# Shared row buffers, fused one-hot and share, and twenty v rows moved to TensorE in a streaming encoder step

**Profile.** The page is one execution under the profiler, slowest core; times in us unless marked ns, Lnnn a source line. Parts: engine busy times, 40 slices in busy tenths (PEclk is TensorE's granted clock), DMA queues, the critical chain, the costliest instruction groups (busy, mean ns, idle before and its releaser), DMA issues. The chain is left out here.

```text
span 2010.7 us, 22983 instructions
## 1 busy us (share of the span) xinstructions
PE 1665.9 (83%) x7298; PEld 1095.3 (54%) x7298; DVE 1516.7 (75%) x3202; ACT 600.3 (30%) x2064; POOL 1076.4 (54%) x943
## 2 busy tenths in 40 slices
PE   8999789999968865699663757779999999999990
PEld 7595446664537634388342456764456656565440
DVE  2379865666856799757959567679699998998667
ACT  1332552224611023010112015541045534452000
POOL 3037676556754344432535544337557776767542
PEclk9999899999988987795767785558999999999995
DMA  8899999999989997799877895438999999999994
GB/s 296 297 343 384 394 392 409 409 409 411 365 308 355 409 339 253 249 401 359 290 256 249 286 410 193 132 111 329 409 409 380 379 399 409 349 356 392 409 411 181
DMA packets 192351, 679.72 MB, mean 338 GB/s; under 512 B 22656, under 2 KB 27560, under 8 KB 192104
## 3 DMA queue, kind: packets, MB, share of 16 engines
q0 software_dynamic: 129856, 471.52, 62.2%
q1 hardware_dynamic: 62376, 206.75, 26.9%
HBM read 671.02 MB, written 7.75 MB: 338 GB/s over the span
## 5 line engine op out<-in xcount | busy, mean ns | idle before, releaser
L1968 POOL DMA_INDIRECT ubuf<-in_peer_u,idx x576 | 686.4, 1192 | 665.9 <-DVE hid_d L1844 308.6
L1844 DVE CUSTOM_DVE_ANT_0 ubuf<-ubuf,x 128x1024 f32<-128x1024 f32 x426 | 515.7, 1222 | 155.2 <-DMA ubuf<-in_peer_u,idx 151.6
L1968 POOL DMA_INDIRECT vbuf<-in_peer_v,idx x320 | 372.3, 1163 | 191.0 <-issue 76.1
L1147 PE MATMUL mixer<-wring,big 128*128 128x512 f32 x856 | 392.8, 613 | 0.0
L1147 PEld LDWEIGHTS mixer<-wring,big 128*128 128x128 f32 x856 | 164.0, 196 | 193.1 <-issue 193.1
L1457 ACT ACTIVATE bias<-bias 128x37 f32<-128x37 f32 (+1 forms) x768 | 190.4, 320 | 234.7 <-DVE bias L1920 234.3
L1085 PE MATMUL acc<-vbuf,diag 128*128 128x512 f32 x416 | 199.8, 614 | 25.0 <-DMA vbuf<-in_peer_v,idx 24.4
L1857 DVE SCALAR_TENSOR_TENSOR stage<-vbuf,coef,stage 128x1024 f32<-128x1024 f32 x128 | 164.2, 1283 | 16.1 <-DMA vbuf<-in_peer_v,idx 15.7
L1069 PE MATMUL mixer<-stage,wring 128*128 128x128 f32 x1280 | 162.7, 287 | 14.3 <-DMA wring<-in_w_pq 10.2
L1069 PEld LDWEIGHTS mixer<-stage,wring 128*128 128x128 f32 x1280 | 156.2, 201 | 25.7 <-DMA wring<-in_w_pq 10.6
L800 PE MATMUL mixer<-big,wring 128*128 128x128 f32 (+1 forms) x1056 | 150.6, 312 | 14.4 <-DMA wring<-in_w_qk 14.4
(11 more groups left out here) (298 smaller groups left out, 2180.8 us busy)
## 6 DMA issues: line engine op xcount, KB each, us to landing
wring<-in_peer_v SPq DMA_DIRECT2D x107, 512.0 KB, 6.8
wring<-in_w_pq SPq DMA_DIRECT2D x80, 512.0 KB, 8.2
wring<-in_w_qk SPq DMA_DIRECT2D x66, 512.0 KB, 8.6
wring<-in_w_out SPq DMA_DIRECT2D x40, 512.0 KB, 7.0
wring<-in_w_v SPq DMA_DIRECT2D x25, 512.0 KB, 8.8
stage<-in_peer_v SPq DMA_DIRECT2D x21, 512.0 KB
ubuf<-in_peer_u,idx POOLq DMA_INDIRECT x576, 8.5
vbuf<-in_peer_v,idx POOLq DMA_INDIRECT x320, 9.4
```

What stands on the lines that cost most here:

```text
L1147: last = pe.matmul(acc_d[q][hf], big[:, home * DBLK + q * P:home * DBLK + (q + 1) * P], w[:, hf * 512:(hf + 1) * 512], start=False, stop=n ...
L1844: nc.vector.tensor_tensor_reduce(out=u, in0=u, in1=x, scale=1.0, scalar=0.0, op0=ALU.mult, op1=ALU.add, accum_out=h).then_inc(u_used, 1)
L1968: pool.indirect_dma_start(buf, None, a[table], bass.IndirectOffsetOnAxis(ap=idx[p][:, at:at + 1], axis=0)).then_inc(landed_, 16)
```

**Starting point.**

- median of 3 runs (lowest to highest): 2009.09 us (2004.04 to 2011.17)
- the profiled execution: 2012.72 us, span 2010.7 us
- PE busy: 1665.9 us (83%)
- DVE busy: 1516.7 us (75%)
- ACT busy: 600.3 us (30%)
- POOL busy: 1076.4 us (54%)
- DMA moved: 679.72 MB, mean 338 GB/s
- mean granted TensorE clock: 0.865

**Task.**

```python
def block(xs):                                   # 128 tokens
    q = (xs @ w_pq).reshape(PEER_BLOCK, PEER_HEADS, 2, PEER_QDIM // 2)
    sc = jnp.einsum('thpd,hpnd->thpn', q, sub_keys)
    s, i = lax.top_k(sc, PEER_TOPK)              # 16 of 128 keys, twice
    ...
    eidx = jnp.take_along_axis(cidx, sel, axis=-1)   # 8 heads x 16 = 128 experts of 16384 for each token
    g = jax.nn.softmax(top, axis=-1)
    hid = jnp.einsum('td,thkd->thk', xs, u_tab[eidx])
    a = g * jax.nn.gelu(hid, approximate=False)
    return jnp.einsum('thk,thkd->td', a, v_tab[eidx])
```

**Modification.** The u and v buffers (six each) become one list of twelve: `buffer_plan` gives a job the buffer that comes free first, a u row of a block with v rows only one of the first six, a lone u row any of the twelve. The first twenty v rows of block 3 (slots 384 to 403) go to TensorE, with a merge of `acc` into `y_rows` of their own. VectorE makes `hot_i` already scaled: four TENSOR_SCALARs (equal, then times) of 128 x (54 or 37) in place of one TENSOR_TENSOR of four times the width, and ScalarE's scaling step goes, so the lags of the groups shrink from 3 and 4 to 2 and 3. The first piece uses the two PSUM banks of `mixer` instead of those of `acc`.

```diff
--- before.py
+++ after.py
@@ -137,9 +137,14 @@
     return k if k < SLOTS else k - len(DENSE) * SLOTS
 
 
+MERGE = (SLOTS, NBP * SLOTS - SLOTS + 20)
+
+
 def on_tensor(k):
 
-    return part_of(k) == 0 and k >= 3 and (62 <= k < 122 or k % 3 != 2)
+    if part_of(k) == 0:
+        return k >= 3 and (62 <= k < 122 or k % 3 != 2)
+    return MERGE[1] - 20 <= k < MERGE[1]
 
 
 ROWS = [k for k in range(JSLOTS) if has_row(k)]
@@ -159,8 +164,23 @@
     return plan
 
 
-U_PLAN = ring_plan(range(JSLOTS), URING)
-V_PLAN = ring_plan(ROWS, VRING)
+
+
+def buffer_plan():
+
+    plan, free_at, last, had = {}, [0] * (URING + VRING), [None] * (URING + VRING), [0] * (URING + VRING)
+    for j in range(JSLOTS + V_AT):
+        jobs = [("u", j, range(URING) if has_row(j) else range(URING + VRING), U_LAG)] if j < JSLOTS else []
+        if j >= V_AT and has_row(j - V_AT):
+            jobs.append(("v", j - V_AT, range(URING, URING + VRING), V_LAG))
+        for table, k, allowed, lag in jobs:
+            b = min(allowed, key=lambda n: (free_at[n], n))
+            plan[table, k] = (b, last[b], had[b])
+            last[b], had[b], free_at[b] = (table, k), had[b] + 1, k + lag + 1
+    return plan
+
+
+BUFFERS = buffer_plan()
 D_PLAN = ring_plan(range(PE_COUNT[JSLOTS]), DRING)
 
 
@@ -223,7 +243,7 @@
 GROUPS_D = DBLK // TOK
 DRING_T = 6
 HOTS = 3
-S_LAG, G_LAG, OUT_LAG = 1, 3, 4
+G_LAG, OUT_LAG = 2, 3
 ROWS_AT = 56
 
 
@@ -304,8 +324,9 @@
                 ("w", p, W_STEPS) + tuple(w), ("t", p, len(t_plan(p))) + tuple(t)]
     for q, p in enumerate(GATHERED):
         end = float(end_of(p) + V_LAG)
-        if q == 0:
-            out.append(("m", q, 1, end + 1.0, end + 2.0))
+        if q < LAST_Q:
+            merge = MERGE[q] + V_LAG + (1.0 if q == 0 else -0.3)
+            out.append(("m", q, 1, merge, merge + 1.0))
         out.append(("f", q, 1, end + 1.2, end + 2.2))
         rows = 510.0 if q == 0 else end + 4.0
         out.append(("n", q, 2, rows, rows + 3.0))
@@ -423,8 +444,7 @@
         onehot_r = vflat[0:BUCKETS, 0:FLEN]
         relb = vflat[0:BUCKETS, 2 * D:2 * D + 4]
 
-        u_buf = [ubuf[:, n, :] for n in range(URING)]
-        v_buf = [vbuf[:, n, :] for n in range(VRING)]
+        row_buf = [ubuf[:, n, :] for n in range(URING)] + [vbuf[:, n, :] for n in range(VRING)]
         diags = [diag[:, n, :] for n in range(DRING)]
 
         tiles = [wring[:, n, :] for n in range(WRING)] + [stage[:, D:2 * D]]
@@ -489,7 +509,7 @@
 
         x_mid = mixer[:, D:2 * D]
         acc_p = [acc[:, 0:512], acc[:, 512:D]]
-        banks = [acc[:, 0:512], acc[:, 512:D], ps_s[:, D:D + 512], ps_t[:, :]]
+        banks = [ps_s[:, D:D + 512], ps_t[:, :], acc[:, 0:512], acc[:, 512:D]]
         acc_d = [[ps_s[:, 0:512], ps_s[:, 512:D]], [ps_o[:, 0, :], ps_o[:, 1, :]]]
         acc_d2 = [ps_s[:, 0:D], ps_o2]
 
@@ -569,12 +589,10 @@
         pick_done = sem("pick_done")
         idx_done = sem("idx_done")
         held_in = sem("held_in")
-        u_in = [sem(f"u_in{n}") for n in range(URING)]
-        v_in = [sem(f"v_in{n}") for n in range(VRING)]
+        rows_in = [sem(f"rows_in{n}") for n in range(URING + VRING)]
         tile_in = [sem(f"tile_in{n}") for n in range(DRING_T)]
         spread_done = sem("spread_done")
         hot_done = sem("hot_done")
-        hot_scaled = sem("hot_scaled")
         bank_done = sem("bank_done")
         bank_out = sem("bank_out")
         gelu_d = sem("gelu_d")
@@ -1077,13 +1095,16 @@
             for j in range(J_STEPS):
                 v = j - V_LAG
                 if v >= 0 and has_row(v) and on_tensor(v):
-                    n = PE_COUNT[v]
+                    n, q = PE_COUNT[v], GATHERED.index(part_of(v))
+                    first = n == PE_COUNT[part_of(v) * SLOTS]
+                    if first:
+                        wait(pe, acc_read, q)
                     pe.wait_ge(diag_done, n + 1)
-                    b, _, nth = V_PLAN[v]
-                    pe.wait_ge(v_in[b], 16 * (nth + 1))
+                    b, _, nth = BUFFERS["v", v]
+                    pe.wait_ge(rows_in[b], 16 * (nth + 1))
                     for hf in range(2):
                         last = pe.matmul(acc_p[hf], diags[D_PLAN[n][0]],
-                                         v_buf[b][:, hf * 512:(hf + 1) * 512], start=n == 0, stop=n + 1 == PE_COUNT[JSLOTS])
+                                         row_buf[b][:, hf * 512:(hf + 1) * 512], start=first, stop=n + 1 == PE_COUNT[MERGE[q]])
                     last.then_inc(vP_used, 1)
                 yield
 
@@ -1103,13 +1124,14 @@
                 b, before = BANK_PLAN[BANK_AT[u]]
                 if before is not None:
                     pe.wait_ge(bank_out, before + 1)
-                elif b < 2:
-                    pe.wait_ge(acc_read, 1)
+                elif b >= 2:
+                    pe.wait_ge(acc_read, LAST_Q)
                 return banks[b]
 
             def turn(u):
                 if u[1] == 0:
                     pe.wait_ge(max_done, a_end(SMP))
+                    pe.wait_ge(t_out, T_BASE[NB])
                 pe.wait_ge(a_made, u[1] + 1)
                 bank = bank_free(u)
                 for c, src in enumerate((row_d[u[1]][:, 0, :], row_d[u[1]][:, 1, :], hid_d[u[1]][:, :])):
@@ -1118,7 +1140,7 @@
 
             def shares(u):
                 g_, w = G_INDEX[u], CHUNKS[u[1]][1] - CHUNKS[u[1]][0]
-                pe.wait_ge(hot_scaled, g_ + 1)
+                pe.wait_ge(hot_done, g_ + 1)
                 bank = bank_free(u)
                 for t in range(TOK):
                     last = pe.matmul(bank[:, t * w:(t + 1) * w], hot_j[g_ % HOTS][:, t * P:(t + 1) * P],
@@ -1449,14 +1471,6 @@
         def sweep_scalar(act, _):
 
 
-            def scale(u):
-                g_, w = G_INDEX[u], CHUNKS[u[1]][1] - CHUNKS[u[1]][0]
-                act.wait_ge(hot_done, g_ + 1)
-                for t in range(TOK):
-                    cols = hot_i[g_ % HOTS][:, t * w:(t + 1) * w]
-                    last = nc.scalar.activation(cols, cols, ACT.Copy, scale=jig[:, 2, u[2] * TOK + t:u[2] * TOK + t + 1])
-                last.then_inc(hot_scaled, 1)
-
             def shares_out(u, bank):
                 lo, hi = CHUNKS[u[1]]
                 if u[1:] == (0, 0):
@@ -1474,8 +1488,6 @@
                 return last
 
             for s in range(D_STEPS):
-                if S_LAG <= s < len(USERS) + S_LAG and USERS[s - S_LAG][0] == "g":
-                    scale(USERS[s - S_LAG])
                 if s >= OUT_LAG and USERS[s - OUT_LAG] in BANK_AT:
                     u = USERS[s - OUT_LAG]
                     bank = banks[BANK_PLAN[BANK_AT[u]][0]]
@@ -1835,9 +1847,9 @@
                         h = hid[:, s % MARKS:s % MARKS + 1]
                     else:
                         h = hid_d[DENSE.index(p)][:, k - p * SLOTS:k - p * SLOTS + 1]
-                    b, _, nth = U_PLAN[k]
-                    dve.wait_ge(u_in[b], 16 * (nth + 1))
-                    u, x = u_buf[b], x1[p][:, :]
+                    b, _, nth = BUFFERS["u", k]
+                    dve.wait_ge(rows_in[b], 16 * (nth + 1))
+                    u, x = row_buf[b], x1[p][:, :]
                     if k in MID_OF:
                         dve.wait_ge(x_placed, MID_OF[k])
                         x = x_mid
@@ -1852,9 +1864,11 @@
                         dve.wait_ge(acc_made, q + 1)
                     else:
                         dve.wait_ge(vD_used, n)
-                    b, _, nth = V_PLAN[v]
-                    dve.wait_ge(v_in[b], 16 * (nth + 1))
-                    nc.vector.scalar_tensor_tensor(y_rows[q], v_buf[b], coef[:, c:c + 1], y_rows[q], ALU.mult, ALU.add)\
+                    if q == 1:
+                        dve.wait_ge(acc_read, 2)
+                    b, _, nth = BUFFERS["v", v]
+                    dve.wait_ge(rows_in[b], 16 * (nth + 1))
+                    nc.vector.scalar_tensor_tensor(y_rows[q], row_buf[b], coef[:, c:c + 1], y_rows[q], ALU.mult, ALU.add)\
                         .then_inc(vD_used, 1)
                 yield
 
@@ -1871,8 +1885,8 @@
             if q == LAST_Q:
                 dve.wait_ge(joined, 1)
                 y = acc
-            elif q == 0:
-                dve.wait_ge(acc_read, 1)
+            else:
+                dve.wait_ge(acc_read, q + 1)
             for hf in range(2):
                 last = nc.vector.bn_stats(stats2[:, n, hf, :], y[:, hf * 512:(hf + 1) * 512])
             link(last)
@@ -1880,9 +1894,9 @@
             yield
 
         def m_vector(dve, q):
-            dve.wait_ge(vP_used, PE_COUNT[end_of(0)])
-            wait(dve, vD_used, DV_COUNT[end_of(0)])
-            dve.wait_ge(acc_made, 1)
+            dve.wait_ge(vP_used, PE_COUNT[MERGE[q]])
+            wait(dve, vD_used, DV_COUNT[MERGE[q]])
+            dve.wait_ge(acc_made, q + 1)
             nc.vector.tensor_tensor(y_rows[q], y_rows[q], acc[:, :], ALU.add).then_inc(acc_read, 1)
             yield
 
@@ -1916,9 +1930,10 @@
```

(36 more changed lines are left out.)

**After the run.** Run time went up by 1.4%.

| | before | after |
|---|---|---|
| median of 10 runs | 2010.32 us | 2037.79 us (2032.42 to 2046.26) |
| ratio (95% interval) | | 1.0137 (1.0115 to 1.0159) |
| the profiled execution, span | 2012.72, 2010.7 us | 2027.68, 2025.8 us |
| PE / DVE / ACT busy | 1665.9 / 1516.7 / 600.3 us | 1710.4 / 1601.2 / 441.5 us |

The kernel became slower by 1.4%. One of the four executions of the kernel with the fused instruction alone (2462.64 us) and one of thirteen of the kernel before (2653.34 us) were in a slower state, which the medians include and the ratios leave out.

What follows compares the result with a forecast made beforehand. Past 1400 us VectorE, TensorE and DMA were taken as all nearly full, before that the order of VectorE's work as the bound. The terms -30 - 20 + 34 = -16 us gave 1993 us, range 1955 to 2027.

Steps and rivals of the forecast that it cites:

- Twelve buffers instead of six: Lone u rows, about 540 to 1190 us: gathers run further ahead, about half of VectorE's 65.9 us of waits goes, -30 us.
- The first piece gives -20 us: First piece, 1190 to 1380 us: VectorE lost 25.1 us to TensorE; only its waits can go, its work stays, -20 us.
- The later groups cost +34 us: 128 later groups: 0.48 us more VectorE work each, 61 us in all, hidden where VectorE has idle time, +34 us.
- the price: Each group: one 375 ns TENSOR_TENSOR becomes four TENSOR_SCALARs of at least 214 ns, at least 0.48 us more on VectorE.
- the overlap: 128 later groups: added work is hidden where VectorE has idle time, so +34 us was counted of 61 us.
- all nearly full past 1400 us: Past 1400 us: VectorE, TensorE and DMA are all nearly full; VectorE is busy 99.76 of 100 us in 1700 to 1800.
- The strongest way to the other side: Whole kernel: later groups cost their full 61 us, first piece gives nothing, buffers give only 30 us, ending at 2035 us.
- Its three terms: Later groups cost the full 61 us, TensorE at half clock gives nothing in the first piece, buffers give only 30 us.
- the ring: Lone u rows, about 540 to 1190 us: twelve buffers instead of six give only 30 us.

**Why the prediction was wrong.**

Terms: the sweep multiplies 128 tiles of v rows with matrices of shares; "behind tile 0" is from its first matmul to the end. The shares are built in groups. The first piece (64 groups) must be whole before tile 0, the 128 later groups are built between the tiles.

**The main cause.** The kernel became 1.4% slower because in the 128 later groups, built while VectorE was already full, one wide compare on VectorE and a scaling on ScalarE became four small instructions on VectorE. The four, 37 columns wide, take 0.84 us from the start of the first to the start of what follows, the wide one of 148 columns 0.23 us, so a group costs 0.61 us more. VectorE's work behind tile 0 grew by 76 us and the stretch by 73 us (639 to 712 us), all of it between the first and the last later group: VectorE was busy there for 352 of 366 us before and for 429 of 437 us after. With the fused instruction kept only in the first piece the kernel took 1958.5 us instead of 2037.8 us; with the fused instruction and its shorter lags as the only change it took 2074.7 us.

The prediction was 1993 us (-16 us), the measured median 2037.8 us (+27 us). Its steps, one by one, by medians:

- *Twelve buffers instead of six give the lone u rows -30 us, by halving VectorE's waits of 66 us.* Right. Alone they gave -25 us (1985.7 against 2010.5 us). The waits for gathered u rows in 500 to 1150 us fell by more than half, from 66 to 26 us.
- *The first piece gives -20 us, as VectorE's waits for TensorE go while its work stays the same.* Right in the mechanism and near in size: 12 - 39 = -27 us, from the runs that add the moved rows and banks, then the fused instruction there. VectorE's waits for TensorE in the piece fell from 45.9 to 4.6 us; its work for the groups grew by 37 us instead of 31, against 26 us of v rows taken away. Not foreseen was how the parts depend on each other. Moved rows and banks without the fused instruction cost 12 us (1985.7 to 1997.7 us), with VectorE's waits for TensorE in the piece at 68.5 us instead of 45.8 us (with the shared buffers alone). The fused instruction alone shortened the piece from 169.4 to 154.0 us and left VectorE busy for 153.7 of them; with the v rows gone from VectorE too, the piece took 142.8 us. So the moved rows and banks paid only together with the fused instruction, which paid alone too. The moved rows and the banks weren't tried apart.
- *The later groups cost +34 us: 0.48 us for each of 128, 61 us, nearly half of it hidden in VectorE's idle time.* This is the step that failed; it measured +79 us (1958.5 to 2037.8 us; 73 us against the kernel with the lags of before), more than both gains. It failed twice.
  First, the price: 0.61 us a group was true, 78 us in place of 61. The four small instructions were priced rightly (4 x 214 ns = 0.86 us, measured 0.84 us). Too much was deducted for the one they replace: 0.375 us, the duration of the 216 columns of the first piece, where the later ones have 148 columns and take only 0.23 us from start to start, since successive instructions overlap.
  Second, the overlap: some 27 us were taken as hidden, and next to nothing was. Behind tile 0 VectorE's idle time was 87.8 us before and 84.4 us after. VectorE, TensorE and DMA were not all nearly full past 1400 us, as the prediction had it: between the first and the last later group VectorE idled for 14 us before and 8 us after, and the other 74 us (77 us after) lay where no group is built, ahead of them and behind. There the new work didn't fall.
- *The strongest way to the other side, 2035 us.* That was close to 2038 us, in part by luck. Its three terms (+61, nothing from the first piece, -30) add up to 2040 us and not 2035; the ring gave 25 us, but the later groups cost more than the full 61 us, and the first piece did give 27 us, with TensorE's clock up from 0.51 to 0.78. These errors nearly cancel.

The measured parts are -24.8, +12.0, -39.1 and +79.3 us. They are steps from one kernel to the next, so that they add up to the whole (+27.3 us) is no further proof.

TensorE's lower clock behind tile 0 (0.94 to 0.89) isn't the cause but goes with it: it is back at 0.94 as soon as the small instructions are gone from there, with the moved rows and banks in place. One step more between VectorE's and TensorE's work on a group left the stretch at 708 us, so the shorter lags aren't the cause either. With the small instructions of the later groups replaced by two wide ones (compare, multiply), ScalarE still unused, the stretch took 681 us, 42 us more than with ScalarE's scaling, for 44 us of added work: the loss goes with the work.

The Trainium skill, page "VectorE: DVE Perf Modes", section "The TRN2 errata — SBUF-src ops pay a fixed extra latency per instruction", says that many small tiles pay a fixed cost each where one large tile pays it once. The trace agrees, with 0.21 us for 37 columns against 0.23 us for 148. The cycle count of the same section (58 plus the columns at 0.96 GHz, no faster mode assumed) would give 0.10 us for 37 columns, an estimate from that page; the trace shows twice that. The section itself says that this count comes out too low for a single operation and that about 150 cycles were measured in place of 58, which would give 0.19 us, again an estimate from that page.

VectorE's waits for gathered rows behind tile 0 hardly changed (65.7 us before, 61.3 us after), though the DMA rate there fell from 374 to 336 GB/s. The two belong to different times. All but 5 or 6 us of the waits lie where no group is built, and there the DMA engines are as full as before: 411 GB/s before and 409 GB/s after in 1900 to 1950 us. The mean is lower because the same data (239 MB, rate times time) spread over 73 us more.

Left open: what the moved rows and the banks do by themselves, and which of them let TensorE's clock rise in the first piece; and whether the shorter lags cost a few us.

**What to carry to other kernels.**

Before an operation is moved to an engine for the sake of a stage where it waits, look at every stage that runs the same line: here the fused form was worth 39 us in the stage where VectorE waited for TensorE and TensorE for ScalarE, and cost 79 us in the stage where VectorE was full, and the same change with each stage given its own form was 2.7% faster than the kernel before. Count short instructions by number, not by columns. Take what is added and what is taken away in the same measure, from start to start, and from the shape of the stage in question. Idle time of the receiving engine hides new work only where it lies in the same stretch as that work.

**What the runs showed of the hardware.**

- A TENSOR_SCALAR with two per-partition scalars, 128x37 in float32, took as long (300 ns, 210 ns start to start) as a TENSOR_TENSOR of 128x148 (301 ns, 230 ns start to start). Not all of that is the fixed cost of any instruction. A TENSOR_TENSOR of 128x512 took 0.60 us start to start, so beside about 1.0 ns a column it has some 0.08 us of its own, and the small TENSOR_SCALAR at the same rate some 0.17 us; these are estimates from the two widths. No run compares the two kinds at one width.
- With more work on TensorE in the first piece its granted clock was higher and its small matmuls were faster. Without the 80 v-row matmuls the clock was 0.50 to 0.51 in that piece, close to the lower level of 1.2 GHz throughout, with or without ScalarE in the ring. With them it was 0.70 (nothing fused), 0.78 (the whole change) and 0.83 (fused in the first piece alone), and a share matmul fell from 421 ns to 316 ns with the whole change. These kernels have the other banks too, so that the v-row matmuls alone raised the clock isn't shown. Two stretches of 50 us inside the piece, first with the shared buffers alone, then with the fused instruction in the first piece alone and the rest of the change (busy PE, PEld, DVE, ACT, POOL, clock, DMA share, GB/s):

```profile
1250.00:1300.00 50.00, 36.60 (x160) 34.70 (x159) 34.39 (x71) 25.53 (x105) 17.20 (x12) 0.50 0.42 126
```

```profile
1250.00:1300.00 50.00, 42.33 (x223) 32.12 (x223) 48.35 (x158) 12.11 (x41) 15.86 (x15) 0.84 0.49 151
```

TensorE was busy for 36.6 of 50 us at clock 0.50 and for 42.3 us at 0.84; in both the share matmuls are the bulk of the instructions.
